# The first Strassen group of each MLP: its first copy and joins ahead of the preceding group's activations

## The edit

Six edits, all in the two layers of the first block, all on ACT and DVE. PE, POOL and SP keep their instructions and their order.

1. ACT copies A.0 of chunk 1 right behind weight copy 0 of B, ahead of the other weight copies of B and of chunk 0's activations.
2. ACT's weight copies 3 to 6 of B go ahead of chunk 0's activations.
3. ACT copies B.0 between the second and the third of chunk 0's activations, and no longer among the rows of `w_down`.
4. DVE's three joins of A go ahead of chunk 0's relus and low parts, with B's sums 3 and 5 right behind them.
5. Chunk 0's results get three buffers (`u0_q`: the second half of `tmp`, both of `sq`), squared in place, since the joins of A now fill the first half of `tmp`.
6. The waits on two buffers (ACT on `hid_lo_done`, DVE on `hid_sq`) go; DVE's fourth relu waits for the first low part instead.

```diff
+        u0_q = [tmp[1], sq[0], sq[1]]
...
                 def hidden(n):
                     act.wait_ge(sems["bank_free"], BANKS + HALF * pl.up[0] + n + 1)
-                    if n >= 2:
-                        act.wait_ge(*at("hid_lo_done", n - 1))
-                    sg["hid_sq"].by(act.activation(sq[n % 2][:], tmp[n % 2][:], ACT.Square))
+                    sg["hid_sq"].by(act.activation(u0_q[n % 3][:], u0_q[n % 3][:], ACT.Square))
                     act.wait_ge(*at("hid_sq", n + 1))
-                    sg["hid_hi_done"].by(act.activation(hid_hi[:, n, :], sq[n % 2][:], ACT.Copy))
+                    sg["hid_hi_done"].by(act.activation(hid_hi[:, n, :], u0_q[n % 3][:], ACT.Copy))
...
                 units_hi(act, ua, 6, 7)
-                units_hi(act, ua + 1, 0, 3)
-                for n in range(4):
-                    hidden(n)
+                units_hi(act, ua + 1, 0, 1)
+                p1_copy(1, 0)
+                units_hi(act, ua + 1, 1, 7)
+                hidden(0)
+                hidden(1)
+                p1_copy(1, 1)
+                hidden(2)
+                hidden(3)
                 for j in range(1, CH1):
                     ua = u_slot(j)
-                    units_hi(act, ua + 1, 3, 7)
-                    p1_copy(j, 0)
+                    if j >= 2:
+                        units_hi(act, ua + 1, 3, 7)
+                        p1_copy(j, 0)
                     rows_hi(act, ua + 2, 0, 4)
                     rows_hi(act, ua + 3, 0, 3)
-                    p1_copy(j, 1)
+                    if j >= 2:
+                        p1_copy(j, 1)
                     rows_hi(act, ua + 3, 3, 4)
...
                 units_sum(dve, ua + 1, 0, 2)
+                middle(1, 0)
+                units_sum(dve, ua + 1, 2, 4)
                 dve.wait_ge(sems["rstd_ready"], pl.n_mlp.i + 1)
                 for n in range(4):
                     dve.wait_ge(sems["bank_ready"], HALF * pl.up[0] + n + 1)
-                    if n >= 2:
-                        dve.wait_ge(*at("hid_sq", n - 1))
+                    if n == 3:
+                        dve.wait_ge(*at("hid_lo_done", 1))
                     sg["bank_free"].by(dve.scalar_tensor_tensor(
-                        out=tmp[n % 2][:], in0=ps[:, HALF * st.groups[pl.up[0]].half + n, :], scalar=0.0, in1=rstd[:],
+                        out=u0_q[n % 3][:], in0=ps[:, HALF * st.groups[pl.up[0]].half + n, :], scalar=0.0, in1=rstd[:],
                         op0=ALU.max, op1=ALU.mult))
                     if n >= 1:
                         low(n - 1)
                 low(3)
                 for j in range(1, CH1):
                     ua = u_slot(j)
-                    units_sum(dve, ua + 1, 2, 4)
                     if j >= 2:
+                        units_sum(dve, ua + 1, 2, 4)
                         for m in range(4):
                             add_out(pl.down[j - 2][1], m, 4 + m)
-                    middle(j, 0)
+                        middle(j, 0)
                     middle(j, 1)
```

More of the change, by code:

```diff
@@ L1903, in low @@
                     dve.wait_ge(*at("hid_hi_done", n + 1))
-                    sg["hid_lo_done"].by(dve.tensor_tensor(hid_lo[:, n, :], sq[n % 2][:], hid_hi[:, n, :].bitcast(F32),
+                    sg["hid_lo_done"].by(dve.tensor_tensor(hid_lo[:, n, :], u0_q[n % 3][:], hid_hi[:, n, :].bitcast(F32),
                                                            ALU.subtract))
```

## The computation

```python
def hybrid_layer(x, attn_norm_w, w_in, ..., mlp_norm_w, w_up, w_down, pos):
    h = rms_norm(x, attn_norm_w)
    ...
    x = x + mixed @ w_out
    h = rms_norm(x, mlp_norm_w)
    return x + jnp.square(jax.nn.relu(h @ w_up)) @ w_down
```

## Where the time went without the edit

| | |
|---|---|
| median of 3 executions | 2425.5 us (2423.82 to 2426.17) |
| the profiled execution | 2424.22 us |
| its span from first to last instruction | 2422.4 us |
| PE busy | 2356.3 us, 97% of the span |
| DVE, ACT, POOL busy | 1282.5, 1043.1 and 1205.9 us |
| mean granted TensorE clock | 0.993 of full |

### Profiler output for the unedited kernel

The page is one execution under the profiler, slowest core; times in us unless marked ns, Lnnn a source line. Parts: engine busy times, 40 slices in busy tenths (PEclk is TensorE's granted clock), DMA queues, the critical chain, the costliest instruction groups (busy, mean ns, idle before and its releaser), DMA issues. The chain is left out here.

```text
span 2422.4 us, 32552 instructions
## 1 busy us (share of the span) xinstructions
PE 2356.3 (97%) x12840; PEld 1930.8 (80%) x12840; DVE 1282.5 (53%) x2210; ACT 1043.1 (43%) x1654; POOL 1205.9 (50%) x915
## 2 busy tenths in 40 slices
PE   8999989999999999899999999999999999999997
PEld 6777678989877767798988769888889769788887
DVE  4687576574448866656465445322224768322224
ACT  5345563443443456444345455422124485322223
POOL 4434267777344253777773453443444334444442
PEclk9999999999999999999999999999999999999999
DMA  5213122323222121232332212323322312322331
GB/s 165 76 61 105 36 94 98 104 88 104 89 88 87 53 96 53 87 105 92 101 115 89 87 36 70 105 72 102 105 90 102 105 51 89 105 88 86 104 104 53
DMA packets 153975, 214.58 MB, mean 89 GB/s; under 512 B 7776, under 2 KB 94944, under 8 KB 153568
## 3 DMA queue, kind: packets, MB, share of 16 engines
q1 hardware_dynamic: 153824, 212.51, 27.2%
HBM read 208.30 MB, written 2.10 MB: 87 GB/s over the span
## 5 line engine op out<-in xcount | busy, mean ns | idle before, releaser
L409 POOL TENSOR_TENSOR w_lo<-raw,w_hi 128x512 fp32r<-128x512 f32 (+2 forms) x600 | 770.3, 1318 | 1008.2 <-ACT w_hi L348 1000.3
L447 PE MATMUL ps<-h_hi,w_hi 128*128 128x512 f32 (+1 forms) x1248 | 508.9, 408 | 11.3 <-POOL w_lo L409 11.3
L447 PE MATMUL ps<-h_hi,w_lo 128*128 128x512 f32 (+1 forms) x1248 | 489.5, 392 | 0.0
L447 PE MATMUL ps<-h_lo,w_hi 128*128 128x512 f32 (+1 forms) x1248 | 489.0, 392 | 0.0
L348 ACT ACTIVATE w_hi<-raw 128x2048 fp32r<-128x2048 f32 (+2 forms) x145 | 247.5, 1726 | 235.6 <-PE ps L447 98.6
L447 PE MATMUL ps<-hid_hi,w_hi 128*128 128x512 f32 x736 | 292.7, 398 | 4.7 <-DVE hid_lo L1113 2.7
L447 PEld LDWEIGHTS ps<-h_hi,w_hi 128*128 128x128 f32 (+1 forms) x1248 | 234.7, 188 | 75.2 <-issue 18.2
L447 PE MATMUL ps<-hid_hi,w_lo 128*128 128x512 f32 x736 | 288.0, 391 | 0.0
L447 PE MATMUL ps<-hid_lo,w_hi 128*128 128x512 f32 x736 | 287.6, 391 | 0.0
L447 PEld LDWEIGHTS ps<-h_lo,w_hi 128*128 128x128 f32 (+1 forms) x1248 | 234.4, 188 | 52.8 <-issue 5.6
L447 PEld LDWEIGHTS ps<-h_hi,w_lo 128*128 128x128 f32 (+1 forms) x1248 | 233.9, 187 | 53.1 <-issue 0.4
(11 more groups left out here) (376 smaller groups left out, 4949.8 us busy)
## 6 DMA issues: line engine op xcount, KB each, us to landing
raw<-in_w_down SPq DMA_DIRECT2D x32, 1024.0 KB, 5.1
raw_u<-in_w_up SPq DMA_DIRECT2D x28, 1024.0 KB, 5.4
raw<-in_ffn_w_gate SPq DMA_DIRECT2D x44, 512.0 KB, 3.9
raw<-in_ffn_w_up SPq DMA_DIRECT2D x44, 512.0 KB, 4.9
raw<-in_w_in SPq DMA_DIRECT2D x20, 1024.0 KB, 5.1
raw<-in_ffn_w_down SPq DMA_DIRECT2D x20, 1024.0 KB, 5.0
raw<-in_w_out SPq DMA_DIRECT2D x8, 1024.0 KB, 5.2
raw<-in_ev_w_in SPq DMA_DIRECT2D x8, 1024.0 KB, 5.2
```

The source lines that it names most:

```text
L409: pool.tensor_tensor(slot.lo(k)[:, 0:slot.width], raw[r][:, k, 0:slot.width], slot.hi(k)[:, 0:slot.width].bitcast(F32), ALU.subtract).then ...
L447: mm = pe.matmul(o, lh, rh, start=first and q == 0, stop=last and q == 2, skip_group_check=True)
```

## Timing with the edit

Run time went down by 0.7%.

The changed kernel took **2407.5 us** (median of 4 executions, 2405.6 to 2409.0) against 2424.7 us for the kernel before on the same chip (2422.2 to 2426.2): ratio 0.993, 95% interval 0.9913 to 0.9947, so 0.7% faster. The forecast was 2406.3. The profiled execution has a span of 2405.3 us, 17.1 less than the 2422.4 of before. In the changed kernel's code the lines named here have moved by between 1 up and 8 down against the rows ahead of the prediction.

What follows compares the result with a forecast made beforehand. PE bounds the kernel, at 97% of the span. Removing a gap worth 12.0 us a layer, less a new 2.4 us wait at B.5, gives 19.2 us in both layers: 2425.5 to 2406.3 us, range 2401 to 2411.

Steps and rivals of the forecast that it cites:

- The gap and its cause: PE's 10.4 us without work before A.4, from ACT's late copy of A.0; with slow clock worth 12.0 us a layer.
- Joins of A at no cost: DVE's joins of A, moved ahead, run 334.7 to 336.0; PE at A.5 has no wait or a tenth.
- The end of B's sums and the chain behind it: Sum 5 ends at 338.35; joins of B behind a 9.9 us chain of low parts make PE wait 2.4 us at B.5.
- T: End of B's sum 5 on DVE, put at 338.35; 337.25 without waiting for POOL, 339.4 with 1.7 us a sum.
- rival (a): Low parts do not meet POOL, or T comes early: wait at B.5 0 to 0.9 us, 2401.5 to 2403.3; chance 0.22.
- The clock: the step that failed: Forecast took PE at full clock, granted clock 1.00, from A.3 to the down-projection, with no price behind B.5's wait.
- rival (b): New wait at B.5 drops the clock: 1.4 us a layer, or wait up to 3.5; 2409 to 2411; chance 0.12.
- The sum: 12.0 gained less 2.4 waited is 9.6 us a layer, 19.2 in both; 2406.3 us from a median of 2425.5.
- (c): Clock drops behind the new wait and stays down through B.5, B.6 and 22 us of down-projection: 2456 us; chance 0.03.
- (d): Gap before A.4 is not ACT's copy, PE also needing POOL's low part of A.4: 2425.5 us; chance 0.03.
- (e): New wait is much longer, 5 to 8 us a layer, POOL and DVE alternating throughout: 2411 to 2418; chance 0.10.

Runs made afterwards that it cites:

- joins_a_late: Changed kernel with DVE's joins of A back behind chunk 0's low parts and B.0's copy behind the fourth activation: 2427.7 us, ratio 1.0011 to the kernel before.
- copy_b_late: Changed kernel with ACT's copy of B.0 put back among the rows of `w_down`: 2421.2 us, ratio 0.9986 to the kernel before.
- relus_first: Changed kernel with three relus of chunk 0 ahead of the first low part on DVE, joins of B still last: 2409.3 us, ratio 0.9932 to the kernel before.
- filler: Changed kernel with 16 extra, unused matmuls on PE ahead of its wait at B.5: 2406.7 us, ratio 0.9922 to the kernel before.

## Review

### Why the prediction was right, point by point

**The gap and its cause.** Right. The wait on `p_more` is gone, A.4 follows A.3 at once, and the 12.0 us a layer that the gap was worth are confirmed by the least stretch: 26.5 - 14.4 = 12.1. Both links were needed, as joins_a_late shows, and so was the early copy of B.0 (copy_b_late).

**Joins of A at no cost.** Right: 334.71 to 336.02, with 0.08 us lost at A.5 ("no wait or a tenth").

**The end of B's sums and the chain behind it.** T was put at 338.35, and the last sum runs from 337.67 to 338.35. The four low parts end at 342.84, 344.55, 346.27 and 347.20, against T + 4.45, 6.3, 8.1 and 8.87 = 342.8, 344.65, 346.45 and 347.2. The wait was put at 2.4, and B.5 starts 2.39 and 2.40 us late. This rested on DVE and POOL taking turns, and rival (a), no meeting, is out: three of the low parts took 1.18 to 1.59 us while POOL was at work and the fourth 0.69 while it paused. The Trainium skill, page "SBUF — State Buffer", section "Who interferes with whom", says that a VectorE instruction with both inputs in SBUF and one of GpSimd that reads SBUF shut each other out; the trace agrees, and relus_first shows it a second time (0.69 and 1.75 for the same instruction).

**The clock: the step that failed.** The sum took granted clock 1.00 from A.3 to the down-projection, so nothing for what follows the wait. It measured 1.56 us in each layer, 3.1 in both. That is rival (b), whose price of 1.4 was nearly right and whose chance of 0.12 was too small. The two rows that bounded it were 1.35 us without work (kept) and 2.58 (dropped); 2.4 lies next to the second, and I set that row aside because it stood in a stage of small matmuls. The runs speak for the size of the idle time here: 0.23, 0.5, 1.29 and 1.71 us (the last in filler, chunk 2) kept the clock, 2.23, 2.43, 2.95, 8.4 and 11.5 did not. What an idle time between 1.71 and 2.23 does is not shown.

**The sum.** 19.2 us were forecast. The two stretches gave 16.3 (19.2 less 3.1 is 16.1; the rest is the gap's worth, 12.1 a layer instead of 12.0), and 0.8 came on top behind layer 2, which no step foresaw and which I do not count as the change's. Another 0.8 is the starting point: the forecast was taken off a median of 2425.5 us of the kernel before, and with a fourth execution (2422.2) that median is 2424.7. Together the two brought the time from 2.9 us above the forecast to 1.2. That the median comes so near is luck to this extent; the step on the clock was short by 3.1.

**The rest.** No wait at the rows of `w_down`, no wait in chunks 2 to 7 that is due to the change, the second transfer's copy 3.4 us earlier (350.8 against 354.23; the forecast said 3). Rivals (c), (d) and (e) did not come: the clock is back after some 3.3 us, the copy was the cause, and the wait stayed at 2.4.

### What to carry to other kernels

When a stall has a chain behind it, move every link ahead of the work that nobody needs yet, and then ask for the next join what now stands in front of it: here the copy alone gave nothing, copy and joins gave 17 us, and the joins of the second half 4 to 5 more. Price an idle time of PE together with the matmuls behind it, and take for that the row that is nearest in length, whatever the stage it comes from. The last microseconds of such a gain can be taken by the next place of the same kind: three kernels whose stretch in layer 1 was 1.6 to 3.3 us shorter than the changed kernel's were 1.6 to 2.3 us slower on the way to layer 2. Nearly all of that was B.4 waiting for the copy of B.0 in a later chunk (0.75, 1.26 and 1.94 us), where the copy is still queued behind a transfer, and PE waiting for POOL's rows of `w_down`. No run moved that later copy, so what it would give is not shown. And the engine that the profile names behind a wait is to be checked against the order of the work: here it named POOL, which had long made what the product needs.

### What the runs showed of the hardware

- The clock behind a wait of 2.2 us fell at once in layer 1 and only after nine matmuls at full pace in layer 2; the loss was 1.56 us in both.
- The slow time after a wait was not always the same in layer 1: 3.3 us after 2.23 us of idleness, 2.9 after 2.95, 3.6 after 11.5 and 4.6 after 8.4. It does not simply grow with the wait.
- An instruction of DVE with both inputs in SBUF took 0.68 to 1.80 us, and how long was set by what POOL did beside it. When POOL got its next work 1.5 us sooner, DVE's chain became longer and PE's wait grew from 2.23 to 2.95 us (relus_first).
